# Expert weights copied half a chunk at a time, with fixed places for the copies

### What does this kernel compute?

```python
def moe_swiglu(x, w_router, w1, w3, w2):
    ...
    top_logits, top_idx = lax.top_k(logits, TOP_K)          # 2 of 8 experts for each of 256 tokens
    gates = jax.nn.softmax(top_logits, axis=-1)
    ...
    def expert_block(args):
        xb, e = args
        h = jax.nn.silu(xb @ w1[e]) * (xb @ w3[e])          # D_MODEL 1024 -> FFN_EXPERT 3584
        return h @ w2[e]                                    # 3584 -> 1024
    y = lax.map(expert_block, (x_blocks, block_expert)).reshape(rows, D)
    y = y * gate_pad[:, None].astype(y.dtype)
    out = jnp.zeros((n_tok + 1, D), y.dtype).at[tok_pad].add(y)[:n_tok]
    return out.reshape(B, T, D)

def first_block(x, ...):
    for l in range(DEPTH):                                  # DEPTH = 2
        mix = hybrid_mixer(x, ...)
        x = layer_norm(DEEPNORM_ALPHA * x + mix, ...)
        if l % 2 == 0:
            ff = swiglu(x, ffn_w1[l // 2], ffn_w3[l // 2], ffn_w2[l // 2])
        else:
            ff = moe_swiglu(x, ...)
        x = layer_norm(DEEPNORM_ALPHA * x + ff, ...)
    return x

def reference(...):
    x = first_block(...)
    return second_block(x, ...)                             # attention and dense layers, no experts
```

### What was edited?

Each half of a chunk has a semaphore of its own. VectorE and ScalarE copy the first half's columns of steps 1 and 2, then of step 0, once the first half is there, then the second half's columns of steps 0 to 2 in one copy for each place (three steps wide), and then both halves of the last step into the place of step 0. The three copy places are step 0, 1 and 2 of every chunk, and lie side by side in the arena. TensorE waits for copies twice in a chunk and no longer four times. The work at the end of a phase (silu, take_rows) stands after the first copies. The gathered rows XG move in part into the ring (slots 4 and 5), and with them the maps used at the end, so that the weights for these two slots are loaded after the combination of the experts' rows and after the context.

```diff
         mring = [ring[:, 0:8192], arena_at(0, 8192)]
-        CB = [ap.rearrange("p (j c) -> p j c", j=NDYN)
-              for ap in (ring[:, 8192:8192 + NDYN * 256], arena_at(8192, NDYN * 256), arena_at(12032, NDYN * 256))]
-        XG = arena_at(15872, KD * NROW).rearrange("p (k r) -> p k r", k=KD)
+        CB = arena_at(8192, 3 * NDYN * 256).rearrange("p (k j c) -> p k j c", k=3, j=NDYN)
+        XG = [arena_at(19712 + NROW * k, NROW) if k < 3 else ring[:, 8192 + NROW * (k - 3):8192 + NROW * (k - 2)]
+              for k in range(KD)]
...
-        SELG = arena_at(15872, TT * NROW).rearrange("p (t r) -> p t r", t=TT)
-        SELT = arena_at(17408, NG * T).rearrange("p (g t) -> p g t", g=NG)
-        IOTA2 = arena_at(18944, NROW)
+        SELG = ring[:, 8192:8192 + TT * NROW].rearrange("p (t r) -> p t r", t=TT)
+        SELT = ring[:, 9728:9728 + NG * T].rearrange("p (g t) -> p g t", g=NG)
+        IOTA2 = ring[:, 11264:11264 + NROW]
...
-            eng.wait_ge(sem("copied_dve"), CK * (c + 1))
-            eng.wait_ge(sem("copied_act"), CK * (c + 1))
+            eng.wait_ge(sem("copied_dve"), 2 * (c + 1))
+            eng.wait_ge(sem("copied_act"), 2 * (c + 1))
+
+        def half_in(eng, c, h):
+
+            eng.wait_ge(sem(f"moe_h{h}{c % 2}"), 16 * (c // 2 + 1))
+
+        def blocks_of(c, e, h, first, last):
+
+            return mring[c % 2][:, bass.ds(e, 1024)].rearrange("p (h k c) -> p h k c", h=2, k=CK)[:, h, first:last]
+
+        def last_step_of(c, e):
+
+            return mring[c % 2][:, bass.ds(e, 1024)].rearrange("p (h k c) -> p h k c", h=2, k=CK)[:, :, CK - 1]
+
+        def block_copy(j, h, first, last):
+
+            return CB[:, first:last, j, h * P:(h + 1) * P]
...
-                    sp.dma_start(to[:, :, h], src).then_inc(sem(f"moe_w{c % 2}"), 16)
-
-            for n in range(SLOT0["moe"], len(SOURCE)):
-                i = n - SLOT0["moe"]
-                if i < RING:
-                    if n % RING < 4:
-                        chunk_over(sp, NCH - 2)
-                    else:
-                        unit_over(sp, (CK * NCH - 1) // 3 * 3)
-                    slot_dma(n % RING, ws_b[SOURCE[n][1]]).then_inc(sem(f"weights{n % RING}"), 16)
-                    if i == RING - 1:
-                        sp.wait_ge(sem("combined"), KD)
-                        sp.dma_start(X[:, 0], ctxT).then_inc(sem("ctx_in"), 16)
-                else:
-                    stream(n)
+                    sp.dma_start(to[:, :, h], src).then_inc(sem(f"moe_h{h}{c % 2}"), 16)
+
+            def after_experts(n):
+
+                slot_dma(n % RING, ws_b[SOURCE[n][1]]).then_inc(sem(f"weights{n % RING}"), 16)
+
+            first = SLOT0["moe"]
+            chunk_over(sp, NCH - 2)
+            for n in range(first, first + RING):
+                if n % RING < 4:
+                    after_experts(n)
+            sp.wait_ge(sem("combined"), KD)
+            sp.dma_start(X[:, 0], ctxT).then_inc(sem("ctx_in"), 16)
+            for n in range(first, first + RING):
+                if n % RING >= 4:
+                    after_experts(n)
+            for n in range(first + RING, len(SOURCE)):
+                stream(n)
...
-                        pe.wait_ge(sem(f"moe_w{c % 2}"), 32 * (c // 2 + 1))
+                        for h in range(2):
+                            half_in(pe, c, h)
...
-                            x = XG[:, k] if i < PK else HT[:, (PK * part + k) % 5]
+                            x = XG[k] if i < PK else HT[:, (PK * part + k) % 5]
...
-                            pe.wait_ge(sem("copied_dve"), u + 1)
-                            pe.wait_ge(sem("copied_act"), u + 1)
+                            pe.wait_ge(sem("copied_dve"), 2 * c + 1 + kk // 3)
+                            pe.wait_ge(sem("copied_act"), 2 * c + 1 + kk // 3)
                             for g in range(2, NG):
                                 if st == 0 and kk == 0 and g % 2 == 0 and ph:
                                     banks_free(pe, ph - 1, g // 2)
-                                ins = rows_by(g, kk, lambda b: CB[u % 3][:, min(b - NE, NDYN - 1)])
+                                ins = rows_by(g, kk, lambda b: CB[:, kk % 3, min(b - NE, NDYN - 1)])
                                 if last and kk == CK - 1 and g % 2:
                                     ins.then_inc(sem("rows_done"), 1)
...
                         ended = ends_phase(c - 1) and PHASES[ph - 1][1] < PK
-                        if ended:
-                            for b in range(NB if flips_first(c) else 1):
-                                silu(ph - 1, b)
-                        act.wait_ge(sem(f"moe_w{c % 2}"), 32 * (c // 2 + 1))
-                        for kk in range(CK):
-                            u = CK * c + kk
-                            if kk == 1 and ended:
-                                if flips_first(c):
-                                    store_flip(up_index(ph - 1))
-                                else:
-                                    silu(ph - 1, 1)
-                                    silu(ph - 1, 2)
-                            if u >= 3:
-                                unit_over(act, u - 3)
+
+                        def copies(h, first, last):
+
                             for j, e in enumerate(mine):
                                 act.reg_mov(at, act.to_reg(e))
                                 e = act.snap(at, min_val=0, max_val=1024 * (NE - 1))
-                                src = mring[c % 2][:, bass.ds(e, 1024)].rearrange("p (h k c) -> p h k c", h=2, k=CK)[:, :, kk]
-                                ins = a.activation(CB[u % 3][:, NDVE + j].rearrange("p (h c) -> p h c", h=2), src, ACT.Copy)
-                            ins.then_inc(sem("copied_act"), 1)
+                                ins = a.activation(block_copy(NDVE + j, h, first, last), blocks_of(c, e, h, first, last), ACT.Copy)
+                            return ins
+
+                        def last_copies():
+
+                            for j, e in enumerate(mine):
+                                act.reg_mov(at, act.to_reg(e))
+                                e = act.snap(at, min_val=0, max_val=1024 * (NE - 1))
+                                ins = a.activation(CB[:, 0, NDVE + j].rearrange("p (h c) -> p h c", h=2), last_step_of(c, e),
+                                                   ACT.Copy)
+                            return ins
+
+                        half_in(act, c, 0)
+                        if c:
+                            unit_over(act, CK * c - 2)
+                        copies(0, 1, 3)
+                        if ended:
+                            for b in range(NB):
+                                silu(ph - 1, b)
+                        if c:
+                            unit_over(act, CK * c - 1)
+                        copies(0, 0, 1)
+                        if ended and flips_first(c):
+                            store_flip(up_index(ph - 1))
+                        half_in(act, c, 1)
+                        copies(1, 0, 3).then_inc(sem("copied_act"), 1)
+                        unit_over(act, CK * c)
+                        last_copies().then_inc(sem("copied_act"), 1)
                         if ended and not flips_first(c):
...
-                        ended = ends_phase(c - 1)
-                        if ended:
-                            for b in range(NB if flips_first(c) else 1):
-                                take_rows(ph - 1, b)
-                        dve.wait_ge(sem(f"moe_w{c % 2}"), 32 * (c // 2 + 1))
-                        for kk in range(CK):
-                            u = CK * c + kk
-                            if kk == 1 and ended and not flips_first(c):
-                                take_rows(ph - 1, 1)
-                                take_rows(ph - 1, 2)
-                            if u >= 3:
-                                unit_over(dve, u - 3)
+
+                        def copies(h, first, last):
+
                             for j, e in enumerate(mine):
                                 dve.reg_mov(at, dve.to_reg(e))
                                 e = dve.snap(at, min_val=0, max_val=1024 * (NE - 1))
-                                src = mring[c % 2][:, bass.ds(e, 1024)].rearrange("p (h k c) -> p h k c", h=2, k=CK)[:, :, kk]
-                                ins = v.tensor_copy(CB[u % 3][:, j].rearrange("p (h c) -> p h c", h=2), src)
-                            ins.then_inc(sem("copied_dve"), 1)
+                                ins = v.tensor_copy(block_copy(j, h, first, last), blocks_of(c, e, h, first, last))
+                            return ins
+
+                        def last_copies():
+
+                            for j, e in enumerate(mine):
+                                dve.reg_mov(at, dve.to_reg(e))
+                                e = dve.snap(at, min_val=0, max_val=1024 * (NE - 1))
```

(26 more changed lines are left out.)

### Where does the old version spend its time?

How to read it: one execution, slowest core, us unless ns; L and a number is a source line. 1 busy time by engine, 2 the same in 40 slices (tenths; PEclk the granted TensorE clock), 3 DMA queues, 4 the chain that set the end, 5 groups by cost and what they waited for, 6 DMA issues and landing times.

```text
span 3079.1 us, 70494 instructions
## 1 busy us (share of the span) xinstructions
PE 2840.3 (92%) x27226; PEld 2034.7 (66%) x27226; DVE 1670.0 (54%) x5070; ACT 1172.8 (38%) x3189; POOL 0.2 (0%) x4
## 2 busy tenths in 40 slices
PE   9989999989988988898889889988899998999998
PEld 7858887867554555555545556444588887657887
DVE  5642004574566666666666674775577643554321
ACT  3121002221565666666656663254222310243210
POOL 0000000000000000000000000000000000000000
PEclk9999999998999999999999999999999999999999
DMA  5444434364799999999999992200122212211441
GB/s 219 168 178 166 156 143 150 137 247 140 241 331 328 334 335 331 332 332 334 331 323 333 331 319 90 68 28 15 64 87 82 96 42 89 103 42 69 151 151 69
DMA packets 205871, 576.23 MB, mean 187 GB/s; under 512 B 6496, under 2 KB 6624, under 8 KB 179040
## 3 DMA queue, kind: packets, MB, share of 16 engines
q1 hardware_dynamic: 205536, 571.72, 53.3%
HBM read 570.65 MB, written 1.05 MB: 186 GB/s over the span
## 4 chain that ended last, share of the span: by engine, by line
PE 56%; DMA 22%; DVE 14%; issue 3%; ACT 3%; DVEq 1%; SPq 1%; ACTq 0%
PE P L539 30%; DMA ring<-ws_moe 21%; PE P L647 13%; DVE arena L2087 4%; PE P L1038 2%; DVE ring L2087 2%; PE P L712 1%; PE P L589 1%; PE P L722 1%; DVE small L1731 1%; PE P L792 1%; DVEq L2084 1%; PE P L731 1%; DMA ring<-ws_b 1%; PE P L989 1%
## 5 line engine op out<-in xcount | busy, mean ns | idle before, releaser
L539 PE MATMUL P<-arena,ring 128*128 128x256 f32 (+1 forms) x1728 | 438.4, 414 | 8.2 <-ACT arena L1338 7.8
L539 PEld LDWEIGHTS P<-arena,ring 128*128 128x128 f32 x1728 | 326.7, 190 | 111.7 <-issue 60.8
L1038 PE MATMUL P<-arena 128*32 128x256 f32 x6496 | 371.1, 380 | 7.6 <-DMA arena<-ws_moe 6.7
L1038 PE MATMUL P<-ring,arena 128*32 128x256 f32 x4256 | 275.9, 408 | 75.0 <-DMA ring<-ws_moe 73.7
L539 PE MATMUL P<-X_sb,ring 128*128 128x256 f32 x1504 | 334.9, 383 | 3.3 <-ACT X_sb L1294 1.6
L539 PEld LDWEIGHTS P<-X_sb,ring 128*128 128x128 f32 x1504 | 287.4, 192 | 45.9 <-issue 3.1
L1038 PEld LDWEIGHTS P<-arena 128*32 128x32 f32 x6496 | 212.2, 110 | 148.8 <-DMA arena<-ws_moe 10.9
L2087 DVE COPY arena<-ring 128x256 f32 x1008 | 211.6, 289 | 143.1 <-DMA ring<-ws_moe 137.7
L1539 ACT ACTIVATE arena<-ring 128x256 f32 x672 | 215.5, 404 | 170.3 <-DMA ring<-ws_moe 162.8
L1038 PEld LDWEIGHTS P<-ring,arena 128*32 128x32 f32 x4256 | 147.6, 117 | 187.0 <-DMA ring<-ws_moe 86.2
L2087 DVE COPY arena<-arena 128x256 f32 x1008 | 211.6, 289 | 73.7 <-DMA arena<-ws_moe 63.3
(11 more groups left out here) (417 smaller groups left out, 3473.5 us busy)
## 6 DMA issues: line engine op xcount, KB each, us to landing
ring<-ws_moe SPq DMA_DIRECT2D x84, 2048.0 KB, 14.2
arena<-ws_moe SPq DMA_DIRECT2D x84, 2048.0 KB, 15.7
ring<-ws_b SPq DMA_DIRECT2D x137, 1024.0 KB, 4.8
ring<-ws_a SPq DMA_DIRECT2D x67, 1024.0 KB, 4.9
cst_sb<-cst SPq DMA_DIRECT2D x1, 1664.0 KB, 10.1
X_sb<-xT SPq DMA_DIRECT2D x1, 1024.0 KB, 5.0
X_sb<-ctxT SPq DMA_DIRECT2D x1, 1024.0 KB, 4.9
out<-Y SPq DMA_DIRECT2D x2, 512.0 KB, 2.6
```

The source lines that it names most:

```text
L539: ins = nc.tensor.matmul(bank(i, n), blockap(s, b % SLOT), rhs(kk), start=kk == 0, stop=kk == k - 1)
L1038: ins = nc.tensor.matmul(acc(g // 2)[BR * j:BR * (j + 1), g % 2], x[:, b * BR:(b + 1) * BR], weights_of(b), start=k == 0, stop=last and kk ...
```

### What were the times without the change?

| what | value |
|---|---|
| median time of 3 runs | 3089.62 us (3088.34 to 3091.1) |
| the profiled execution's own time | 3080.92 us |
| its span in the profile | 3079.1 us |
| PE, DVE, ACT busy | 92%, 54%, 38% of the span |
| expert chunks: issues of first and last | 748.86 us and 1829.19 us |
| DMA of half a chunk: ring buffer, arena buffer | 2048 KB, median 14.2 us and 15.7 us from issue to landing |
| last chunk: first copy, PE's last matmul | 1846.09 us, 1857.18 us |
| PE idle before the matmuls L1038 P<-ring,arena | 75.0 us in total, 73.7 us of it waiting for DMA ring<-ws_moe |

### Did it help?

Change in run time: +10.6%.

The changed kernel takes 3416.12 us (median of 4 runs, 3412.14 to 3422.17) against 3088.98 us before. The ratio is 1.106, with a 95% interval from 1.104 to 1.109. The profiled execution took 3418.64 us, with a span of 3416.9 us.

What follows compares the result with a forecast made beforehand. The prediction took the expert chunks' own transfers as the bound. Gains of 9 us where the queue runs dry and 4.5 us at the end, less 0.5 us for late weight slots, made 13 us less: 3076 us, range 3063 to 3089.

Steps and rivals of the forecast that it cites:

- the transfers bind: Expert layer: the 84 chunks are bound by their own transfers, DMA share 1.00 at 336 GB/s from 1000 to 1200 us.
- a buffer freed sooner buys nothing: Expert chunks, mostly queued: the ring chunk issued at 1201.87 us reaches PE only at 1219.46 us, so earlier freeing gains nothing there.
- 2.9 us and 1.9 us of copies: Copies left behind the second half's landing, 1.9 us for the last step; buffer freed about 6 us after landing, not 8 to 9.
- the number of copies and their elements stay: Expert chunks' copies: the change keeps their number and elements, with four steps' copies counted at 1.9 us each.
- 9 us of the 18 us of excess where the queue runs dry: Ring-buffer issues: pairs of chunks take 25.66 us against a 25.2 us floor, 18 us of excess; half credited, 9 us.
- 4.5 us at the end: Last expert chunk, once: its copies start at the landing, 1846.1 us, and are on the path; about 4.5 us less.
- the first half lands well before the second: Expert chunks: median landing of single halves, 14.2 and 15.7 us, is below the 17.6 us from issue to use.
- the strongest way to slower: Silu and row sums behind the first half's copies delay PE's banks 0.3 us per chunk: 25 us, about 3110 us.

### Why was the prediction wrong?

Forecast was 3076 us, in a range of 3063 to 3089 us; measured are 3416.12 us, 327 us more than before. A chunk of weights took 12.76 us before, from issue to issue, and takes 16.65 us now. **The main cause is that PE's first run-time step of a chunk (the matmuls of one step that read the copied weights) waits for one signal behind the copies of three steps, while the copies of steps 1 and 2 cannot start before PE has finished the third step of the chunk before.** The two waits make a loop in which VectorE's copies and PE's matmuls come one after the other. With the same copies, and only the signals given step by step, the kernel took 3090.4 us; with them given together it took 3368.93 us. That is 279 of the 327 us; the other 47 us go with copying the three steps in one wide copy for each place.

- **That the transfers bind, so that a buffer freed sooner buys nothing:** right for the kernel before: from 1000 to 1200 us its DMA share was 1.00 at 336 GB/s. It stays bound by them only as long as nothing else needs more than 12.76 us a chunk, and that I did not work out for the new order. In the changed kernel the share is 0.81 at 256 GB/s in the same stretch.

- **That behind the landing stay 2.9 us and 1.9 us of copies, so that the buffer comes free about 6 us after landing: this is the step that failed.** It counted copies from the landing, and asked neither what PE does meanwhile nor when a copy place comes free. In the changed kernel, between the end of PE's third step and its next step 0 stand VectorE's 1.9 us (steps 1 and 2, first half), row work of up to 1.9 us, and 5.44 us of copies in one piece. PE has 4.7 us of its own to do there: the last step, 32 matmul instructions in 1.9 us, and three fixed steps, 48 in 2.8 us. Steps 0 to 2 with the fixed blocks' last piece follow, 112 instructions in 7.98 us. With the handovers a turn is 16 to 17.6 us. PE waits 280 us for these copies over the trace (83 waits, 4.6 us the longest).

  That the loop exists could have been read off the diff. For its least length the trace of the kernel before has 112 matmuls, and 18 copies with as many columns as the piece that later took 5.44 us:

```profile
1202.78 6.25 PE L1038 MATMUL P<-arena 128*32 128x256 f32 x112
...
1206.68 3.73 DVE L2087 COPY arena<-arena 128x256 f32 x18
```

  By these the estimate is 1.9 + 1.9 + 3.7 + 6.3 = 13.8 us for a turn with the longest row work and 11.9 us for one with none, before handovers, against 12.76 us of the transfers. Row work stands in two of three chunks. So it could have been seen that the new order has no room left, though not by how much: the slow wide copies and the lower clock, below, lengthen the turn further.

- **PE's room was never put in the sum.** Before, PE was busy 177.6 of 200 us (the mean of 1000 to 1600 us), or 11.3 us of a chunk of 12.76 us. Only 1.4 us of idle time a chunk was to be had. In the changed kernel PE is idle 4.2 us and busy 12.4 us a chunk. So of 3.89 us more, 2.8 us are idle time and 1.1 us are the same number of matmuls taking longer, at a mean granted clock of 0.91 in place of 0.97. In the turn shown at the end, the clock was down to 0.50, its lower level (1.2 GHz), behind 3.1 us without a matmul.

- **That the number of copies and their elements stay, and so their time:** wrong for one shape. On VectorE a copy 128 wide took 0.144 us, one 256 wide 0.212 us, and one 384 wide, to three places, 0.469 us, not the 0.28 us that the first two lead to. With the 384-wide copies split into two and one, and the single signal kept, the kernel took 3260.99 us, 155 us less. The copies themselves explain 1.06 us a chunk, 89 us. About 0.7 us a chunk is PE's busy time, which fell as the granted clock rose. That the shorter idle time raised the clock is the likely link; no run here held the idle time and changed the clock. The chunk's time does not follow the copies alone: with VectorE's piece at 5.44, 4.96 (three single steps, one signal) and 4.38 us it took 16.65, 16.10 and 14.78 us, and why the last step is the larger was not tested. Nor do the parts add up simply: the slow shape costs only because the single signal puts it on PE's path, and inside the 279 us there are idle time and clock as well.

  The Trainium skill, "VectorE: DVE Perf Modes", section "What auto-detection actually checks", says that for an operation with one source, source and destination both in SBUF, the engine takes its 2×_2P mode, two elements a cycle, if the outermost dimensions longer than one are both even or are equal. The trace agrees if the source counts as one run of 384: the destination has three places, an odd number and unlike 384, and its copies took 0.469 us; the split ones to two places took 0.212 us. If the source counted as three steps of 128, the dimensions would be equal and the wide copy should have been fast. No run here shows directly how it is counted.

- **That 9 us of the 18 us of excess where the queue runs dry can be won, and 4.5 us at the end:** not borne out. Where the loop is open (step-by-step signals, halves kept), the kernel is level with the one before, 0.9998 (0.9986 to 1.001), with a DMA share of 0.99 at 327 GB/s from 1000 to 1200 us. Copying the first half early is then harmless and brings nothing measurable. Part of a gain may be spent on the layout, since the old loop with the new layout and fixed places took 3099.95 us, 0.3% more than before; that sum was not tested. The 4.5 us took the last chunk's copies to be on the path. In the trace of the kernel before they were not: from 1844.88 to 1857.18 us PE did matmuls without a pause, and the 11.1 us from the landing at 1846.1 us are about the 11.3 us of matmuls that PE has in any chunk. That the first half lands well before the second is not shown either: 14.2 and 15.7 us are medians over both halves.

- **That the strongest way to slower is the row work behind the first half's copies:** not the cause. It stands in the same place in the kernel with step-by-step signals, which took 3090.4 us. The wait itself is there: PE waits 31.2 us for the sums of rows on the way out in the changed kernel and 30.3 us with step-by-step signals, and no such wait is listed for the kernel before. The copying of each half as it lands is cleared by the same run. In the changed kernel, row work does lengthen the loop, as it stands between the two waits: from issue to issue most chunks on the way out, each with row work, take 17.0 to 17.6 us, and most on the way in 15.8 to 16.9 us.

### What carries over to other kernels?

When two engines feed each other through few buffers, write down the loop for the new order: which wait releases the first copy, which signal releases the first consumer, and all that stands between them on either engine. Merging signals or widening copies saves instructions, but makes the consumer wait for the last of them. Here that put copies and matmuls one after the other in every chunk, 16.10 us where it was 12.89 us with a signal for each step. An engine that is 89% busy beside a DMA share of 1.00 is a second limit, and has to stand in the sum.

### What did the runs show of the hardware?

A VectorE float32 copy of 384 elements a partition to three places took 0.469 us, more than one of 256 and one of 128 together (0.356 us). ScalarE showed no such step: 62 us for 144 copies 384 wide, 0.43 us each, against 0.325 us for 256 and 0.216 us for 128.

PE pays twice for its idle time here. In the changed kernel, after 3.13 us without work at 1266.9 us, 32 matmul instructions took 3.20 us; the next 32 of the same kind took 1.91 us:

```profile
1266.93 3.20 PE L1058 MATMUL P<-arena 128*32 128x256 f32 x32 [3.13 <-DVE arena L2111]
...
1271.23 1.91 PE L1058 MATMUL P<-arena 128*32 128x256 f32 x32
```

By stretch, with PE, PEld, DVE, ACT and POOL busy, then the granted clock, DMA share and GB/s:

```profile
1263.80:1266.90 3.10, 0.00 (x0) 0.00 (x0) 3.08 (x7) 0.81 (x2) 0.00 (x0) 1.00 0.97 318
1266.90:1268.40 1.50, 1.47 (x20) 0.86 (x24) 0.00 (x0) 0.00 (x0) 0.00 (x0) 0.68 1.05 311
1268.40:1269.90 1.50, 1.50 (x20) 0.65 (x13) 0.00 (x0) 0.00 (x0) 0.00 (x0) 0.50 1.01 294
...
1271.20:1273.10 1.90, 1.90 (x37) 0.94 (x29) 1.01 (x6) 1.04 (x4) 0.00 (x0) 1.00 0.03 10
```

The clock is 1.00, the level of 2.4 GHz, through the idle time, is down to 0.50, the level of 1.2 GHz, from 1268.40 to 1269.90 us, when the matmuls run again, and is back at 1.00 from 1271.20 us. The kernel before shows such a fall too, behind its own waits for a transfer: 2.6 us idle up to 1219.4 us, then 0.65 over 4.1 us.
